# Spatial gating placed inside the input projection's stage, v jobs first, and the first output weights fetched one stage early

### What is the reference?

```python
def sgu_mixer(x, w_in, b_in, v_g, v_b, w_s, b_s, w_out):
    z = jax.nn.gelu(x @ w_in + b_in)
    u, v = jnp.split(z, 2, axis=-1)
    v = layer_norm(v, v_g, v_b)
    ...
    w_m = jnp.where(causal, w_s, 0)          # 4 groups, 128 x 128 each
    mixed = jnp.einsum('gts,bnsgc->bntgc', w_m, vc) + b_s.T[:, :, None]
    mixed = mixed.reshape(b_, lp, SGU_WIDTH)[:, :l_]
    return (u * mixed) @ w_out, v
```

### What does the change do?

In the two spatial gating layers the v jobs come before the u jobs. The stage between the projections is gone: the statistics and the norm of v follow the last weight split on VectorE, the three square roots follow the eviction of unit 6 on ScalarE, the addition of `v_b` follows the masks on GpSimd, and the mixing matmuls follow the last unit on TensorE, in two PSUM banks (6 and 7) where six took turns. In all four layers the first four pieces of `w_out` are fetched in the stage before `project_out`: in spatial gating behind the projection's last weights, in the recurrent layers behind the transfers of the third head. In retention they land in `q_T` and `k_T`, in the other layers in a new buffer. With a norm to finish, the first unit waits for `x_lo` in a token job as it did in a feature job.

```diff
                                      .rearrange("(k p) n -> p k n", p=128)).then_inc(w_sem[g % 2][m], 16)
                     if g == 0 and side:
                         side.load(sp, s)
+                if side:
+                    side.store(sp, s)
...
                             pe.wait_ge(s.pad, 6)
                         for k in range(KT):
                             part_ready(g, f, k)
+                            if n == 0 and nm:
+                                pe.wait_ge(s.n_lo, k + 1)
                             for e, (ww, xx) in enumerate(parts):
...
                                                     start=False, stop=True)
                     last.then_inc(s.out, 1)
+                if side:
+                    side.tensor(pe, s)
...
                     width = T if j.kind == "feature" else j.width
                     nc.scalar.activation(dst, ps[0:dst.shape[0], n % 6, 0:width], j.func, bias=bias,
                                          scale=j.scale / W_SCALE).then_inc(s.out_used, 1)
+                    if side and n == 6:
+                        side.scalar(act, s)
...
                 for g in range(1, len(jobs)):
                     low(g)
+                if side:
+                    side.vector(dve, s)
...
+    def load_first(sp, s, w, slots):
+        for k in range(4):
+            sp.dma_start(slots[k], w[128 * k:128 * k + 128, :]).then_inc(s.first, 16)
+
+    def project_out(w, src, kt, layer, w_in):
...
-            w_in = sb("w_in", [128, 4, D], ctx=ctx)
...
-                for k in range(kt):
-                    if k >= 4:
-                        sp.wait_ge(s.lo, k - 3)
-                    sp.dma_start(w_in[:, k % 4, :], w[128 * k:128 * k + 128, :]).then_inc(w_sem[k % 4], 16)
+                for k in range(4, kt):
+                    sp.wait_ge(s.lo, k - 3)
+                    sp.dma_start(w_in[k % 4], w[128 * k:128 * k + 128, :]).then_inc(w_sem[k % 4], 16)
                 for n in range(RING):
                     sp.dma_start(raw[:, n], query_block(layer, n)).then_inc(s.ahead, 16)
                 sp.wait_ge(s.ahead, 16 * RING)
...
                     nc.scalar.copy(s_hi[:, k, :], src[:, k, :]).then_inc(s.src_hi, 1)
-                    act.wait_ge(w_sem[k % 4], 16 * (k // 4 + 1))
                     if k >= 4:
+                        act.wait_ge(w_sem[k % 4], 16 * (k // 4))
                         act.wait_ge(s.out, k - 3)
-                    nc.scalar.activation(w_hi[:, k % 4, :], w_in[:, k % 4, :], ACT.Copy, scale=W_SCALE
+                    nc.scalar.activation(w_hi[:, k % 4, :], w_in[k % 4], ACT.Copy, scale=W_SCALE
...
+            w_first = sb("w_first", [128, 4, D], ctx=ctx)
+            w_slots = [w_first[:, m, :] for m in range(4)]
...
                 pool.wait_ge(s.spread, 16 * NB)
                 nc.gpsimd.affine_select(out=w_ms[:], in_=w_ms[:], compare_op=ALU.is_ge, fill=0.0, base=0,
                                         pattern=[[0, 4], [1, SAMPLE]], channel_multiplier=-1)
-
-            jobs = [job(GROUP * g, "feature", lambda f, g=g: u_T[:, 4 * g + f, :], ACT.Gelu_apprx_tanh,
-                        b_col[:, 4 * g:4 * g + 4]) for g in range(2)]
-            jobs += [job(D + GROUP * g, "token", lambda i, g=g: v[0:ROWS[i], i, GROUP * g:GROUP * g + GROUP],
-                         ACT.Gelu_apprx_tanh, b_row[:, D + GROUP * g:D + GROUP * g + GROUP]) for g in range(2)]
-            project_in(w_in, jobs, layer, Side(("bias", "loaded", "zero", "spread"), load, mask, 32))
-            with phase("step", "var", "std", "gain", "ready", "mix", "mix_used", "stored") as (block, s):
...
+                for i, (t0, r) in enumerate(TILES):
+                    pool.wait_ge(s.gain, i + 1)
+                    nc.gpsimd.tensor_tensor(v[0:r, i, :], v[0:r, i, :], vb[0:r, :], ALU.add).then_inc(s.ready, 1)
...
+            jobs = [job(D + GROUP * g, "token", lambda i, g=g: v[0:ROWS[i], i, GROUP * g:GROUP * g + GROUP],
+                        ACT.Gelu_apprx_tanh, b_row[:, D + GROUP * g:D + GROUP * g + GROUP]) for g in range(2)]
+            jobs += [job(GROUP * g, "feature", lambda f, g=g: u_T[:, 4 * g + f, :], ACT.Gelu_apprx_tanh,
+                         b_col[:, 4 * g:4 * g + 4]) for g in range(2)]
+            v_units = 6
+
+            def vector(dve, s):
+                link = linker(dve, s.step)
+                dve.wait_ge(s.out_used, v_units)
+                for i, (t0, r) in enumerate(TILES):
+                    nc.vector.bn_stats(out=st[0:r, i, 0, :], in_=v[0:r, i, 0:512])
+                    link(nc.vector.bn_stats(out=st[0:r, i, 1, :], in_=v[0:r, i, 512:1024]))
+                    nc.vector.bn_aggr(out=mv[0:r, i, :], in_=st[0:r, i, :, :].rearrange("p a b -> p (a b)")
+                                      ).then_inc(s.var, 1)
+                for i, (t0, r) in enumerate(TILES):
+                    row = v[0:r, i, :]
+                    dve.wait_ge(s.var, 3)
+                    dve.wait_ge(s.std, i + 1)
+                    link(nc.vector.reciprocal(rs[0:r, i:i + 1], sd[0:r, i:i + 1]))
+                    link(nc.vector.tensor_scalar(row, row, mv[0:r, i, 0:1], rs[0:r, i:i + 1],
+                                                 ALU.subtract, ALU.mult))
+                    nc.vector.tensor_tensor(row, row, vg[0:r, :], ALU.mult).then_inc(s.gain, 1)
+                for f in range(KT):
+                    dve.wait_ge(s.out_used, v_units + f + 1)
+                    dve.wait_ge(s.mix, f + 1)
+                    nc.vector.tensor_tensor(u_T[:, f, :], u_T[:, f, :], ps[:, 6 + f % 2, 0:T], ALU.mult
+                                            ).then_inc(s.mix_used, 1)
+
+            def scalar(act, s):
+                for i, (t0, r) in enumerate(TILES):
+                    act.wait_ge(s.var, i + 1)
+                    nc.scalar.activation(sd[0:r, i:i + 1], mv[0:r, i, 1:2], ACT.Sqrt, bias=eps[0:r, :]
+                                         ).then_inc(s.std, 1)
+
+            def tensor(pe, s):
+                pe.wait_ge(s.ready, 3)
+                for f in range(KT):
+                    bank = 6 + f % 2
+                    if f >= 2:
+                        pe.wait_ge(s.mix_used, f - 1)
+                    for i, (t0, r) in enumerate(TILES):
+                        w = w_m[:, f // 2, :] if i < 2 else w_ms[:, f // 2, :]
+                        nc.tensor.matmul(ps[:, bank, t0:t0 + r], v[0:r, i, 128 * f:128 * f + 128], w,
+                                         start=(i == 0), stop=False, skip_group_check=True)
+                    nc.tensor.matmul(ps[:, bank, 0:T], ones[:], b_s[:, f // 2, :], start=False,
+                                     stop=True, skip_group_check=True).then_inc(s.mix, 1)
+
+            def store(sp, s):
+                load_first(sp, s, w_out, w_slots)
+                sp.wait_ge(s.ready, 3)
+                sp.dma_start(out[6][j].rearrange("b l d -> (b l) d"), v[0:SAMPLE, 2, :]).then_inc(s.stored, 16)
+                sp.wait_ge(s.stored, 16)
+                sp.wait_ge(s.first, 64)
+
+            project_in(w_in, jobs, layer,
+                       Side(("bias", "loaded", "zero", "spread", "step", "var", "std", "gain", "ready", "mix", "mix_used",
+                             "stored", "first"), load, mask, 32, scalar, vector, tensor, store))
+            project_out(w_out, u_T, KT, layer, w_slots)
...
                     for b in range(4, NB):
                         refill(h, b)
+                    if h == 2:
+                        load_first(sp, s, w_out, w_slots)
+                sp.wait_ge(s.first, 64)
                 sp.wait_ge(s.p_out, 16 * H)
...
+            q_T = sb("q_T", [128, H, 2, T], ctx=cg)
+            k_T = sb("k_T", [128, H, 2, T], ctx=cg)
+            w_slots = [tile[:].rearrange("p h k t -> p (h k t)")[:, D * m:D * m + D]
+                       for tile in (q_T, k_T) for m in range(2)]
             with ExitStack() as ctx:
                 v = sb("v", [128, 3, 2048], ctx=ctx)
-                q_T = sb("q_T", [128, H, 2, T], ctx=ctx)
-                k_T = sb("k_T", [128, H, 2, T], ctx=ctx)
...
+            w_first = sb("w_first", [128, 4, D], ctx=cg)
+            w_slots = [w_first[:, m, :] for m in range(4)]
...
-            project_out(io["gla_w_out"][j], g_T, 8, layer)
+            project_out(io["gla_w_out"][j], g_T, 8, layer, w_slots)
```

More of the change, by code:

```diff
@@ L53 @@
 Job = namedtuple("Job", "col kind dest func bias scale width")
-Side = namedtuple("Side", "signals load mask biases")
+Side = namedtuple("Side", "signals load mask biases scalar vector tensor store")
 Norm = namedtuple("Norm", "centre scaled squares deviation high sums offset")
@@ L481, in _ @@
                     low(g)
+                if side:
+                    side.vector(dve, s)
     def job(col, kind, dest, func=None, bias=None, scale=1.0, width=GROUP):
         return Job(col, kind, dest, func or ACT.Copy, bias, scale, width)
-    def project_out(w, src, kt, layer):
+    def load_first(sp, s, w, slots):
```

(29 more changed lines are left out.)

### What did one profiled run look like?

The page is one execution under the profiler, slowest core; times in us unless marked ns, Lnnn a source line. Parts: engine busy times, 40 slices in busy tenths (PEclk is TensorE's granted clock), DMA queues, the critical chain, the costliest instruction groups (busy, mean ns, idle before and its releaser), DMA issues. The chain is left out here.

```text
span 5025.9 us, 114318 instructions
## 1 busy us (share of the span) xinstructions
PE 4716.8 (94%) x49481; PEld 3664.8 (73%) x49481; DVE 3224.6 (64%) x6336; ACT 2199.2 (44%) x3063; POOL 739.4 (15%) x354
## 2 busy tenths in 40 slices
PE   6899999999788999999996799999998799999998
PEld 3677789995435777799964467778997467778997
DVE  3596768544454967687455378677844379577844
ACT  2576333444203773434443167433343267434343
POOL 0363000001201650000010056000001056100000
PEclk8899999999878999999997699999999799999999
DMA  2344444444263544444440344444444244444443
GB/s 92 123 158 160 147 149 148 153 166 162 84 226 124 161 163 148 152 144 152 160 159 25 101 139 162 154 148 150 148 159 143 80 125 161 156 147 151 145 160 123
DMA packets 286871, 717.26 MB, mean 143 GB/s; under 512 B 25795, under 2 KB 103444, under 8 KB 285348
## 3 DMA queue, kind: packets, MB, share of 16 engines
q1 hardware_dynamic: 286374, 709.95, 42.6%
HBM read 679.19 MB, written 30.67 MB: 141 GB/s over the span
## 5 line engine op out<-in xcount | busy, mean ns | idle before, releaser
L1651 DVE SCALAR_TENSOR_TENSOR b_lo<-raw,b_hi 128x1024 f16<-128x1024 f32 x800 | 980.1, 1225 | 894.7 <-ACT b_hi L1460 889.5
L1552 PE MATMUL ps<-x_hi,b_hi 128*128 128x320 f16 x4608 | 1273.1, 300 | 23.4 <-DVE x_lo L253 22.9
L1460 ACT ACTIVATE b_hi<-raw 128x1024 f16<-128x1024 f32 x800 | 842.9, 1054 | 1028.4 <-PE ps L1573 1028.4
L1553 PE MATMUL ps<-x_lo,b_hi 128*128 128x320 f16 x4608 | 1273.7, 300 | 0.0
L1570 PE MATMUL ps<-w_hi,b_lo 128*128 128x256 f16 x4096 | 1118.2, 273 | 0.0
L1570 PE MATMUL ps<-w_lo,b_hi 128*128 128x256 f16 x4096 | 1118.0, 273 | 0.0
L1570 PE MATMUL ps<-w_hi,b_hi 128*128 128x256 f16 x4096 | 1117.7, 273 | 0.0
L1573 PE MATMUL ps<-w_hi,b_lo 128*128 128x64 f16 x4096 | 789.3, 193 | 0.0
L1573 PE MATMUL ps<-w_lo,b_hi 128*128 128x64 f16 x4096 | 789.3, 193 | 0.0
L1573 PE MATMUL ps<-w_hi,b_hi 128*128 128x64 f16 x4096 | 789.0, 193 | 0.0
L1540 POOL TENSOR_TENSOR b_lo<-raw,b_hi 128x1024 f16<-128x1024 f32 x288 | 617.0, 2143 | 874.4 <-ACT b_hi L1458 874.1
(11 more groups left out here) (278 smaller groups left out, 6969.3 us busy)
## 6 DMA issues: line engine op xcount, KB each, us to landing
raw<-in_peer_uT SPq DMA_DIRECT2D x512, 512.0 KB, 3.3
raw<-in_peer_v SPq DMA_DIRECT2D x512, 512.0 KB, 3.3
raw<-in_peer_w_q SPq DMA_DIRECT2D x64, 512.0 KB, 4.0
w_in<-in_ret_w_in SPq DMA_DIRECT2D x48, 512.0 KB, 5.1
w_in<-in_sgu_w_in SPq DMA_DIRECT2D x32, 512.0 KB, 8.1
s_in<-in_state_ret SPq DMA_DIRECT2D x32, 512.0 KB, 5.6
out<-s_new SPq DMA_DIRECT2D x32, 512.0 KB, 3.4
w_in<-in_gla_w_in SPq DMA_DIRECT2D x24, 512.0 KB, 5.0
```

The source lines that it names most:

```text
L1460: nc.scalar.activation(b_hi[:, p], raw[:, p], ACT.Copy, scale=scale_of(n)).then_inc(s.hi, 1)
L1552: nc.tensor.matmul(dst, b_hi[:, p, k, :], x_hi[:, k, :], start=(k == 0), stop=False)
L1553: nc.tensor.matmul(dst, b_hi[:, p, k, :], x_lo[:, k, :], start=False, stop=False)
L1651: nc.vector.scalar_tensor_tensor(out=b_lo[:, p].rearrange("p k e -> p (k e)"), in0=raw[:, p].rearrange("p k e -> p (k e)"), scalar=scale_o ...
```

### How fast was the old version?

| what | value |
|---|---|
| time, median of 3 runs | 5030.19 us (5021.84 to 5031.97) |
| the profiled execution, its own time | 5027.67 us |
| span of its trace | 5025.9 us |
| TensorE matmul busy | 4716.8 us, 94% of the span |
| VectorE busy | 3224.6 us, 64% |
| ScalarE busy | 2199.2 us, 44% |
| GpSimd busy | 739.4 us, 15% |
| mean granted TensorE clock | 0.954 of full speed |
| moved by DMA | 717.26 MB, 143 GB/s on average |

### What happened to the run time?

Change in run time: -1.2%.

The kernel after took 4965.5 us (median of four runs, 4947.35 to 4978.54), the kernel before on the same chips 5026.01 us: a ratio of 0.9877, 95% interval 0.9843 to 0.9912. The profiled execution took 4966.17 us, with a span of 4964.4 us against 5025.9, which is 61.5 us less. TensorE stays the bound.

What follows compares the result with a forecast made beforehand. TensorE, 94% busy, was taken to bound the kernel, so its idle time and clock around the spatial gating count. Terms 37 + 8 + 14 + 2 = 61 us, so 5030 - 61 = 4969 us; range 4948 to 4984.

Steps and rivals of the forecast that it cites:

- the cause it named for the largest part: Before the mixing, layers 0 and 3: v's norm lies beside the u units; 37 us gained, 0 to 3 waiting.
- The smallest of its terms: Output projection's clock after a shorter gap, 1 us, and a longer first unit beside layer 3's norm, 1 us.
- The weights fetched ahead: Before all four output projections: with the first weights already in SBUF, 3.5 us is saved each time, 14 us.
- The mixing's clock: Mixing in layers 0 and 3: starts warm, clock falls after some 4 us; 4 us per layer, 8 in all.
- The forecast's way to a slower kernel: Two recurrent stages: 2 MB fetched early holds up the last head's stores by over 13 us each; slower 0.02.
- Its other half: Inside the projection: ScalarE, blocked on the variances, gives the norm's gain back; with the held-up stores 5045 us, slower 0.02.
- the mixing at full clock throughout: Mixing in both gating layers: clock stays at 1.00, about 12 us per layer; the range's lower end, 4948 us.

### Why the prediction held, and where its terms were off

The forecast was 4969 us, from 4948 to 4984, and the kernel took 4965.5; the cause it named for the largest part is the one the runs show. The smallest of its terms was wrong in its mechanism and by 3.7 us in size, and two were a little too large.

**The main cause is that the norm of v now lies beside the u units.** TensorE stood idle before the mixing for 19.1 us in each of the two gating layers, 38.1 us together, and now for none. The forecast took 37 us, on the reckoning that the norm would end some 24 us after the last v unit and the u units would take 26 to 30 us. Measured: 23.8 us (from 67.3 to 91.1 us) and 26.1 us. With the order of the jobs alone put back, everything else of the change kept, the wait was 36.3 us again and the kernel took 5019.3 us, not to be told from before by its time (ratio 0.9991, interval 0.9975 to 1.0006). The weights fetched ahead still saved 12.9 us of gaps there, but the two recurrences ran 6.7 us longer than in the profile of the kernel before. Putting the gating into the projection's stage saves no more than 0.9 us of that wait per layer by itself; it is the v jobs in front that give the norm something to hide behind.

**The mixing's clock.** The forecast said that the mixing would start at full clock and lose it after some 4 us, worth 4 us per layer. It did so, 3.8 us after the first of its matmuls in layer 0 and 3.4 us in layer 3: in layer 0, of its eight blocks the first two took 1.6 and 1.7 us, the last ones 3.1 each. The gain was 3.3 and 2.9 us, 6.2 instead of 8; in the other executions with the v jobs first and the gating merged it is up to 5.3 us per layer, with a mixing of 19.8 to 22.2 us where 25.1 stood before. The reading behind it was the right one: in the kernel before, 25 us of mixing with TensorE busy throughout never raised the clock from 0.50, so work of that kind could not be expected to hold it. The Trainium skill, in "TensorE: Matmul & The Clock Gate", section "What's actually happening", says that "the default state is throttled, and activity releases the throttle". By that rule alone the warm mixing would have stayed at full clock, an estimated gain of 12.5 us per layer, half of the 25.1; the trace bears the rule out for the fp16 work (0.90 over the first 27 us of layer 0's output projection in the kernel before, which begins at 0.50) and not for these small fp32 matmuls, where 100% busy went with a fall to 0.50.

**The weights fetched ahead.** The forecast took 3.5 us for each of four output projections, 14 in all. The gaps went from 30.3 to 17.8 us: 12.5. With that part alone undone they were 30.8 and, profiled again, 30.9 us. What is left, 4.3 to 4.6 us, is the end of the stage before, the barrier and the three splits by ScalarE and VectorE. The forecast's way to a slower kernel was that the 2 MB fetched early would hold up the stores of the recurrent stages by over 13 us each. It did not happen: a stage that ends late would lengthen the gap behind it, and the gaps behind the two recurrences are 4.4 and 4.5 us, from 8.3 and 7.6. The recurrence of the retention took 148.9 to 152.6 us in three profiles with the fetch and 148.8 to 152.5 in four without. Its other half was that ScalarE, blocked on the variances, would give the norm's gain back. ScalarE did wait for them in layer 0, three times and 3.8 us in all, but TensorE was busy for all 26.1 us of the u units.

**The term that was wrong.** The forecast allowed 2 us more: 1 for a better clock in the output projections after a shorter gap, and 1 for a longer first unit beside layer 3's norm. The runs show neither. The four output projections took 141.4 us before, and 140.6 and 143.4 us in two profiles of the kernel after, so no gain of 1 us can be told there. The wait beside layer 3's norm was 7.4 us before and 7.5 us after. What came in their place are 5.7 us in the two input projections: 6.9 in layer 3, less 1.2 in layer 0, where executions differ by as much (65.6 to 67.1 us). Layer 3's gain came after its norm. In the kernel before, the weights of the second job were issued behind small transfers that wait for a GpSimd memset; a feature job was too short to cover that, TensorE waited 3.8 us, and 6.6 us around the end of that wait were granted a clock of 0.50, with 5.7 us of work in them. A v job in front takes longer than a u job and covers it. The row for it, TensorE's waits for the low half of the weights, stood in the waits of the kernel before and was not put into the sum (us in total, times, longest):
```profile
PE ps L404 <- DVE w_lo L471: 4.0, 2, 3.8
```
With only the order changed in the kernel before, layer 3's projection took 66.6 us instead of 73.6, as in the kernel after.

**The total, and luck in it.** The forecast took off 61 us, and the medians differ by 60.5. That is closer than its terms were: the norm's was 1.1 us too small, the mixing's 1.8 and the fetch ahead's 1.5 too large, and 3.7 us more came from a source that it did not have. Two other numbers do not follow from its terms. With the mixing at full clock throughout they give 4953 us and not 4948, and the way to slower that it priced at 5045 us adds up to 26 + 37 us more than 4969, which is 5032.

**The range.** Two executions of one kernel differ here by as much as the smaller terms. The recurrence of the gated linear attention took 76.2 to 96.8 us in seven profiles (86.7 and 91.2 in two of the kernel after, 96.8 and 76.2 in two of one without the fetch ahead, these on two chips), by the clock granted to it. So the fetch ahead's 12.5 us is read from the gaps, which repeat to 0.1 us from one profile of a kernel to the next, and not from the times. Those disagree: without the fetch ahead the kernel took 4987.2 us as a median of four runs, 21.7 more than the kernel after, but 4961.9 in one run on another chip, where the kernel after took 4969.5. That the fetch ahead lengthens the recurrences by a few us is not excluded. The whole gain is less sure than the sum of the stretches, too: on that chip one run of the kernel before took 5017.5 us, 48.0 more than the kernel after. Why the granted clock of that stretch differs, and whether the chip has a part in it, was not tried and stays open.

### What carries over to other kernels?

When an engine idles for a chain that needs only part of the last stage's output, make that part first, and check that what comes after it is as long as the chain: here 26.1 us of matmuls against 23.8 us of norm. An order chosen for one reason changes other waits too; go through every wait of the stages concerned, small ones as well, because here a wait of 3.8 us cost clock as well, and its stretch gained 6.9 when it went. Where a stage with gaps in it gets a different clock in each execution, compare stretches of the traces rather than whole times.

### What did the runs show of the hardware?

- Matmuls in fp32 of 64 to 320 columns, back to back with their weight loads, ran 25.1 us at a granted clock of 0.50 without raising it, in all six mixings that began there. In the eight that began at 1.00 the clock fell to 0.50 after 3.4 to 6.4 us, with TensorE 100% busy in the records.
- The same 232 matmuls of a recurrence were granted 0.50 to 0.72 of the clock in different executions. These two ends, 20.6 us apart in time, are of identical code on two chips; two profiles of the kernel after differ by 4.5 us.
- Of VectorE's three `tensor_scalar` operations in the norm, all 1024 columns long, the one with no GpSimd work beside it took 0.8 us and the others 2.9 us; in VectorE's timeline of the kernel after the second starts inside GpSimd's addition of 80.26 us:
```profile
78.10 0.82 DVE L626 TENSOR_SCALAR v<-v,mv,rs 128x1024 f32<-128x1024 f32 x1
...
80.28 2.88 DVE L626 TENSOR_SCALAR v<-v,mv,rs 128x1024 f32<-128x1024 f32 x1
```
The Trainium skill, in "GPSIMD Engine Reference", section "8. Key points", says that GpSimd shares its SBUF interfaces with VectorE and contends with some of its instructions; the two rows agree with that. Two such delays of 2.05 us, 4.1 us in all, are a sixth of the 23.8 us from the last v unit to the end of the norm.
